# Four small edits to a layered decoder kernel: zero products at the start, a hand-over on VectorE, attention's scale by token, and the final norm

## The chip, the cores and the metric

The kernel runs on one core of one Trainium2 chip. The metric is the device time of one execution in microseconds (us), the median of the runs of a kernel. One execution was also taken by the hardware profiler; every row below is from it.

## The reference

A decoder trunk of two layers over x (256 tokens, 1024 features), float32. What is computed:

```python
def rms_norm(x, w, eps=1e-6):
    y = x * rsqrt(mean(x * x, axis=-1) + eps)
    return y * w

def swiglu(x, w_gate, w_up, w_down):          # 1024 -> 2816 -> 1024
    return (silu(x @ w_gate) * (x @ w_up)) @ w_down

for i in range(2):
    h = h + 0.5 * swiglu(rms_norm(h, norm_ff1[i]), ...)
    hn = rms_norm(h, norm_mix[i])
    if i == 0:   h = h + concat([ssd_mixer(...), rglru_mixer(...)]) @ hyb_w_out
    else:        h = h + diff_attention(hn, w_qkv, lq1, lk1, lq2, lk2, subln_w, w_o, lambda_init, cos, sin)
    h = h + 0.5 * swiglu(rms_norm(h, norm_ff2[i]), ...)
return rms_norm(h, final_norm)
```

Differential attention has 8 heads of two halves of 64 features; q and k get a partial rotation, each head makes two causal softmaxes, and its weights are the first minus lam times the second, where lam = exp(lq1.lk1) - exp(lq2.lk2) + lambda_init.

## The kernel before

All activations lie feature-major: a tile is 128 features by 256 tokens, and h has eight of them. The program is six phases written one after the other (`PHASES`): feed-forward, hybrid mixer, feed-forward, feed-forward, attention, feed-forward. There is no scheduler: each engine's order is written out by hand in functions such as `att_tensor`, `att_scalar` and `att_vector`, and semaphores link them. Where a phase has steps, the lists `after` (TensorE) and `todo` (ScalarE, VectorE) say behind which pair of weight blocks a small task stands.

Every matrix is multiplied in split precision. A weight block (128 output features by 1024 or 1408 inputs, 512 or 704 KB) is loaded by SyncE's queue into one of four slots of `raw` (`load`, L169), ScalarE rounds it to the high part `whi` (`split_hi`, L180), VectorE subtracts to get the remainder `wlo` (`split_lo`, L185), and TensorE multiplies with both (`multiply`, L196 to L200; `multiply_wide`, L212 and L215). The activations `xn` are split the same way: ScalarE rounds (`residual_hi`, L280) and VectorE makes the remainder (`residual_lo`, L289). A load into a slot waits until the remainder of the block that was in it is made. Two blocks are a pair; `convert_hi` and `convert_lo` do a pair.

A norm's scale by token isn't applied to xn: only its weight is. Squares of h are summed over the tiles by GpSimd (`residual_square`, L313 to L320), summed over features by a product with ones (`token_sums`, L337), rooted on ScalarE (`token_rms`, L347, function Sqrt), inverted on VectorE over 256 columns (`token_scale`, L351), and multiplied into the results later. ScalarE's functions sit in tables: where the function changes to one of another table (Sqrt, Exp, Silu), a table load is put ahead of the activation.

Places of the change:

- **Start.** While the input and the first weights are loaded, TensorE makes `WARM` = 11 products of zeros (L1671) that nobody reads.
- **Hand-over.** A phase returns its last two residual steps as the list `before`; the next phase calls one ahead of each of its first two pairs on each engine. A residual step adds a product to h (L357, or L540 and L542 in a feed-forward phase) and makes the remainder of xn for it (L289). After attention each step is two tiles.
- **Attention.** Behind the second pair, TensorE sums the products for lambda (`lambda_sums`, L1293) and turns the scale by token from a row to two columns with two products (`scale_to_tokens`, L1298). ScalarE then makes Exp for lambda (`lambda_exp`, L1430), copies the scale (`take_scale`, L1446) and reads out the first pair of q and k (`take_qk`, L1453). TensorE's third pair takes the bank of the first. SyncE then copies rotated rows (`turn`, L1272), ahead of later weight loads in its queue; VectorE rotates (`rope`, L1551 to L1560), and TensorE makes the scores (`scores`, L1309 and L1313).
- **End.** The final norm: ScalarE writes h times the norm's weight into `fin` (L278), VectorE multiplies `fin` by the scale (L1701), four times 128x512, and SyncE stores each.

The hybrid mixer already has a norm whose scale goes by columns: sums with one column of ones (`group_sums`), a root on 128x2 (L880), a reciprocal on 128x2 (L1090), and a product of the broadcast column with the identity that spreads it over all partitions again (`group_scale`, L766).

## Time and profile before

| | us |
|---|---|
| median of three runs | 1093.44 (1093.12 to 1094.49) |
| the profiled execution, its own time | 1091.18 |
| its span | 1089.0 |
| TensorE, products (PE) busy | 1056.4, 97% |
| VectorE (DVE) busy | 814.0, 75% |
| ScalarE (ACT) busy | 608.7, 56% |
| GpSimd (POOL) busy | 104.4, 10% |
| mean granted clock of TensorE | 0.984 of full |

The span runs from the first instruction to the last; the execution's own time has 2.2 us around it. [...] PEld is the weight load of a product, which overlaps the product before. One float32 product is two records. [...]

### The profile page before, as it was taken

The numbers are of one execution on the slowest core, as the hardware profiler recorded it, in microseconds if no ns is written. First come the engines' busy times: TensorE is split into PE (matmuls) and PEld (weight loads), VectorE is DVE, ScalarE is ACT, GpSimd is POOL, SyncE is SP. The second block draws the span as 40 slices with busy tenths as digits, with TensorE's granted clock in tenths as the row PEclk, the third lists the DMA queues.
The fourth block names the chain that finished last, engine by engine and source line by source line (L and its number), as shares of the span: only waits on it lengthen the run. The fifth ranks groups of instructions, "written<-read, shape, count | busy, mean of one in ns | idle before, by whom it ended". The sixth has DMA issues, their size and how long they took to land.

```text
span 1089.0 us, 18413 instructions
## 1 busy us (share of the span) xinstructions
PE 1056.4 (97%) x6649; PEld 949.1 (87%) x6649; DVE 814.0 (75%) x1127; ACT 608.7 (56%) x964; POOL 104.4 (10%) x111
## 2 busy tenths in 40 slices
PE   9999999998998999999999999999999989999996
PEld 7888888897888998888888888888899988888885
DVE  6888765799889768887666888766599477888653
ACT  6555544666986445555535555544456746555442
POOL 0200012000131420000111000012000050000011
PEclk9999999998998999999999999999999999999998
DMA  9866676557433556667755666685465445666671
GB/s 254 215 193 193 184 218 177 149 144 210 118 110 107 173 169 192 193 191 209 204 160 157 192 192 192 185 222 164 121 166 161 116 137 173 193 192 200 191 188 39
DMA packets 365601, 189.07 MB, mean 174 GB/s; under 512 B 5840, under 2 KB 364512, under 8 KB 365552
## 3 DMA queue, kind: packets, MB, share of 16 engines
q1 hardware_dynamic: 365296, 187.84, 60.9%
q0 software_dynamic: 256, 0.59, 0.3%
q8 instruction: 29, 0.48, 0.2%
q14 instruction: 20, 0.16, 0.0%
HBM read 186.81 MB, written 1.06 MB: 173 GB/s over the span
## 4 chain that ended last, share of the span: by engine, by line
PE 85%; DVE 9%; ACT 4%; issue 2%; DMA 1%; SPq 0%; DVEq 0%; ACTq 0%
PE psum L212 44%; PE psum L215 23%; PE psum L196 5%; PE psum L200 5%; PE psum L197 4%; DVE wlo L185 3%; DVE arena L953 2%; DVE xn L289 1%; PE psum L1313 1%; ACT whi L180 1%; DMA raw<-in_ffn_gate 1%; DVE arena L941 0%; DVE arena L1037 0%; ACT xn L280 0%; DVE arena L1043 0%
## 5 line engine op out<-in xcount | busy, mean ns | idle before, releaser
L185 DVE TENSOR_TENSOR wlo<-raw,whi 128x1024 fp32r<-128x1024 f32 (+1 forms) x324 | 424.1, 1329 | 67.6 <-ACT whi L180 66.3
L180 ACT ACTIVATE whi<-raw 128x1024 fp32r<-128x1024 f32 (+1 forms) x322 | 351.7, 1113 | 28.5 <-PE psum L200 21.9
L212 PE MATMUL psum<-xn,whi 128*128 128x512 f32 x1408 | 356.1, 394 | 4.9 <-DVE xn L289 4.0
L212 PEld LDWEIGHTS psum<-xn,whi 128*128 128x128 f32 x1408 | 254.5, 190 | 52.6 <-DVE xn L289 5.6
L215 PEld LDWEIGHTS psum<-xn,wlo 128*128 128x128 f32 x1408 | 192.2, 190 | 13.7
L215 PE MATMUL psum<-xn,wlo 128*128 128x256 f32 x1408 | 196.4, 282 | 0.0
L212 PE MATMUL psum<-hid,whi 128*128 128x512 f32 x704 | 171.8, 391 | 0.0
L212 PEld LDWEIGHTS psum<-hid,whi 128*128 128x128 f32 x704 | 128.1, 189 | 24.0
L196 PE MATMUL psum<-xn,whi 128*128 128x256 f32 x480 | 125.2, 296 | 3.0 <-ACT arena L1453 2.2
L197 PE MATMUL psum<-xn,whi 128*128 128x256 f32 x480 | 122.2, 290 | 0.0
L196 PEld LDWEIGHTS psum<-xn,whi 128*128 128x128 f32 x480 | 95.3, 199 | 7.1 <-issue 3.1
L433 ACT ACTIVATE arena<-arena 128x256 f32<-128x256 f32 x88 | 36.9, 419 | 111.8 <-DVE arena L484 111.8
L215 PEld LDWEIGHTS psum<-hid,wlo 128*128 128x128 f32 x704 | 92.9, 191 | 4.9
L197 PEld LDWEIGHTS psum<-xn,whi 128*128 128x128 f32 x480 | 95.5, 199 | 0.2
L215 PE MATMUL psum<-hid,wlo 128*128 128x256 f32 x704 | 94.4, 282 | 0.0
L280 ACT ACTIVATE xn<-h,vec 128x256 fp32r<-128x256 f32 x48 | 23.3, 505 | 122.7 <-DVE h L542 101.4
L437 ACT ACTIVATE hid<-arena 128x256 fp32r<-128x256 f32 x88 | 36.8, 418 | 88.6 <-DVE arena L489 88.6
L494 DVE TENSOR_TENSOR hid<-arena,hid 128x256 f32 (+1 forms) x88 | 37.4, 425 | 59.8 <-ACT hid L437 59.8
L200 PE MATMUL psum<-xn,wlo 128*128 128x256 f32 x480 | 69.2, 288 | 0.0
L313 POOL TENSOR_TENSOR sumsq<-h 128x256 f32<-128x256 f32 x6 | 4.6, 765 | 626.1 <-DVE h L542 496.2
L200 PEld LDWEIGHTS psum<-xn,wlo 128*128 128x128 f32 x480 | 64.1, 198 | 0.0
L484 DVE TENSOR_TENSOR arena<-arena,rb 128x512 f32<-128x512 f32 x88 | 60.9, 692 | 3.1
(204 smaller groups left out, 991.4 us busy)
## 6 DMA issues: line engine op xcount, KB each, us to landing
raw<-in_ffn_gate SPq DMA_DIRECT2D x88, 512.0 KB, 3.8
raw<-in_ffn_up SPq DMA_DIRECT2D x88, 512.0 KB, 3.9
raw<-in_ffn_down SPq DMA_DIRECT2D x64, 704.0 KB, 4.8
raw<-in_hyb_w_in SPq DMA_DIRECT2D x36, 512.0 KB, 4.4
raw<-in_dif_w_qkv SPq DMA_DIRECT2D x24, 512.0 KB, 4.2
raw<-in_hyb_w_out SPq DMA_DIRECT2D x16, 512.0 KB, 4.4
raw<-in_dif_w_o SPq DMA_DIRECT2D x8, 512.0 KB, 4.1
hid<-cs_rows SPq DMA_DIRECT2D x4, 512.0 KB, 6.1
```

The costliest lines, as they stand in the source:

```text
L180: act.activation(whi[:, s, 0:k * P], raw[:, s, 0:k * P], ACT.Copy).then_inc(s_whi, 1)
L185: dve.tensor_tensor(wlo[:, s, 0:k * P], raw[:, s, 0:k * P], whi[:, s, 0:k * P].bitcast(F32), ALU.subtract).then_inc(s_wlo, 1)
L196: pe.matmul(acc, hi[:, j, :], x[:, t, 0, :], start=start and j == 0, stop=False)
L197: pe.matmul(acc, hi[:, j, :], x[:, t, 1, :], start=False, stop=False)
L200: mm = pe.matmul(acc, lo[:, j, :], x[:, k0 + j, 0, :], start=False, stop=stop and j == k - 1)
L212: pe.matmul(acc, hi[:, j, :], x[:, t, :, :], start=start and j == 0, stop=False)
L215: mm = pe.matmul(acc[:, T:2 * T], lo[:, j, :], x[:, k0 + j, 0, :], start=False, stop=stop and j == k - 1)
L280: act.activation(xn[:, d, 0, :], h[:, d, :], ACT.Copy, scale=vec[:, w:w + 1]).then_inc(s_xhi, 1)
L433: act.activation(act_g[:, g, :], gu[:, g, 0, :], ACT.Silu).then_inc(s_silu, 1)
L437: act.activation(hid[:, bass.ds(j, 1), 0, :].rearrange("p a t -> p (a t)"), hu[:, g, :], ACT.Copy).then_inc(s_hhi, 1)
L484: dve.tensor_tensor(gu[:, g, :, :], gu[:, g, :, :], rb2, ALU.mult).then_inc(s_gn, 1)
L494: dve.tensor_tensor(v[:, 1, :], hu[:, g, :], v[:, 0, :].bitcast(F32), ALU.subtract).then_inc(s_hlo, 1)
```

## The change

Four parts:

1. TensorE makes six more zero products behind the eleven; the one numbered 12 waits for the third remainder of xn, and so on to the last for the eighth.
2. In each feed-forward phase but the first, VectorE makes the remainder of the first weight block, then the second residual step of the phase before, then the remainders of the second block and of the next pair. It made both remainders of the first pair ahead of that step.
3. In attention `scale_to_tokens` moves from behind the second pair to behind the ninth, and ScalarE's copy of its result from step 2 to step 10. `lambda_exp` no longer waits for it.
4. The final norm: GpSimd leaves the square of the last tile to ScalarE; the sums are made by products with one column of ones, so that they come out as two columns by token; root and reciprocal are of 128x2; two products spread the scale into a PSUM bank, from which VectorE's four final products read it. A Sqrt of a constant is put into the last down projection, at its third tile.

```diff
--- before.py
+++ after.py
@@ -233,10 +238,11 @@
             for b in (2 * pair, 2 * pair + 1)[:blocks]:
                 split_hi(act, b, b % RING, k, b // RING, ring_full)
 
-        def convert_lo(dve, pair, k, hi_of_second=False):
+        def convert_lo(dve, pair, k, hi_of_second=False, between=lambda: None):
 
             b = 2 * pair
             split_lo(dve, b, b % RING, k)
+            between()
             b += 1
             if hi_of_second:
                 s = b % RING
@@ -312,10 +318,10 @@
                 pool.wait_ge(s_stat, n)
                 pool.tensor_tensor(sumsq[:], h[:, d, :], h[:, d, :], ALU.mult).then_inc(s_acc, 1)
                 return
+            if n == len(phases) and d == DT - 1:
+                return
             pool.wait_ge(s_acc, DT * squares_before(n) + d)
             pool.tensor_tensor(sq[:], h[:, d, :], h[:, d, :], ALU.mult).then_inc(s_sq, 1)
-            if n == len(phases) and d == DT - 1:
-                return
             pool.wait_ge(s_sq, (DT - 1) * squares_before(n) + d)
             pool.tensor_tensor(sumsq[:], sumsq[:], sq[:], ALU.add).then_inc(s_acc, 1)
 
@@ -325,20 +331,46 @@
 
         def token_sums(pe, n):
 
-            end = n == len(phases)
             if n:
-                pe.wait_ge(s_acc, DT * (squares_before(n) + 1) - end)
+                pe.wait_ge(s_acc, DT * (squares_before(n) + 1))
                 pe.wait_ge(s_rms, n)
                 if n == 1:
                     pe.wait_ge(s_const, 32)
             else:
                 pe.wait_ge(s_xadd, 3)
                 pe.wait_ge(s_ones, 16)
-            mm = pe.matmul(sums_bank(n), ones, sumsq[:], start=True, stop=not end)
-            if end:
-                pe.wait_ge(s_sq, (DT - 1) * (squares_before(n) + 1))
-                mm = pe.matmul(sums_bank(n), ones, sq[:], start=False, stop=True)
-            mm.then_inc(s_stat, 1)
+            pe.matmul(sums_bank(n), ones, sumsq[:], start=True, stop=True).then_inc(s_stat, 1)
+
+        last_rms, last_scale = small[:, 0:TC], small[:, 2:2 + TC]
+
+        def last_square(act):
+            act.wait_ge(s_h, DT * len(phases))
+            act.wait_ge(s_acc, DT * len(phases) - 1)
+            act.activation(sq[:], h[:, DT - 1, :], ACT.Square).then_inc(s_lsq, 1)
+
+        def last_sums(pe):
+
+            pe.wait_ge(s_acc, DT * len(phases) - 1)
+            pe.wait_ge(s_rms, len(phases))
+            for c in range(TC):
+                pe.matmul(banks[4 + c][:, 0:1], sumsq[:, c * P:(c + 1) * P], ones[:, 0:1], start=True, stop=False)
+            pe.wait_ge(s_lsq, 1)
+            for c in range(TC):
+                mm = pe.matmul(banks[4 + c][:, 0:1], sq[:, c * P:(c + 1) * P], ones[:, 0:1], start=False, stop=True)
+            mm.then_inc(s_lsum, 1)
+
+        def last_root(act):
+            act.wait_ge(s_lsum, 1)
+            act.activation(last_rms, psum[:, 4:4 + TC, 0:1].rearrange("p c t -> p (c t)"), ACT.Sqrt, scale=1.0 / D,
+                           bias=eps[:, 0:1]).then_inc(s_lrms, 1)
+
+        def last_spread(pe):
+
+            pe.wait_ge(s_lrb, 1)
+            for c in range(TC):
+                mm = pe.matmul(banks[6][:, c * P:(c + 1) * P], last_scale[:, c:c + 1].to_broadcast([P, P]), cst("ident"),
+                               start=True, stop=True)
+            mm.then_inc(s_lbc, 1)
 
         def token_rms(act, n):
             act.wait_ge(s_stat, n + 1)
@@ -464,6 +496,8 @@
                     silu(hb + FT - 2 + e, e)
                     hidden_hi(hb + FT - 2 + e, e, FT - 2 + e)
                 else:
+                    if n + 1 == len(phases) and e == 2:
+                        act.activation(small[:, 4:5], eps[:, 0:1], ACT.Sqrt).then_inc(s_table, 1)
                     residual_hi(act, n + 1, e - 2)
                 convert_hi(act, p0 + FT + e, KD)
             return [lambda: residual_hi(act, n + 1, DT - 2), lambda: residual_hi(act, n + 1, DT - 1)]
@@ -502,16 +536,16 @@
                 product(q, g)
                 hidden_lo(q, g, it * 2 + (g - 2))
 
-            for g in range(2):
-                before[g]()
-                if p0 + g == 0:
-                    for d in range(1, DT):
-                        residual_lo(dve, 0, d)
-                    split_lo(dve, 0, 0, DT)
-                    split_lo(dve, 1, 1, DT)
-                    input_sums(dve)
-                else:
-                    convert_lo(dve, p0 + g, DT)
+            before[0]()
+            if n == 0:
+                for d in range(1, DT):
+                    residual_lo(dve, 0, d)
+                split_lo(dve, 0, 0, DT)
+                split_lo(dve, 1, 1, DT)
+                input_sums(dve)
+            else:
+                convert_lo(dve, p0, DT, between=before[1])
+            convert_lo(dve, p0 + 1, DT)
             token_scale(dve, n)
             if n == 0:
                 for g in range(2):
@@ -1293,6 +1327,7 @@
                 pe.matmul(banks[3][:, 0:2], ones[0:64, :], lprod, start=True, stop=True).then_inc(s_lamp, 1)
 
             def scale_to_tokens():
+                pe.wait_ge(s_lame, 1)
                 pe.wait_ge(s_rb, n + 1)
                 for c in range(TC):
                     mm = pe.matmul(banks[3][:, 2 + c:3 + c], rb[:, c * P:(c + 1) * P], ident[:, 0:1], start=True,
@@ -1367,7 +1402,8 @@
                 mm.then_inc(s_ot, 1)
 
             after = {s: [] for s in range(12)}
-            after[1] += [lambda_sums, scale_to_tokens]
+            after[1] += [lambda_sums]
+            after[8] += [scale_to_tokens]
             after[11] += [lambda: outputs_turned(0)]
             for t in range(AH):
                 after[t + 4] += [lambda t=t: weights_turned(t)]
@@ -1426,7 +1462,6 @@
 
             def lambda_exp():
                 act.wait_ge(s_lamp, 1)
-                act.wait_ge(s_rbt, 1)
                 act.activation(lexp, banks[3][:, 0:2], ACT.Exp).then_inc(s_lame, 1)
 
             def exponentials(t):
@@ -1484,7 +1519,8 @@
                                ACT.Copy, scale=wsub).then_inc(s_ohi, 1)
 
             todo = {s: [] for s in range(14)}
-            todo[2] += [lambda_exp, take_scale]
+            todo[2] += [lambda_exp]
+            todo[10] += [take_scale]
             for t in range(AH):
                 todo[t + 2] += [lambda t=t: take_qk(t)]
             for t in range(AH):
@@ -1667,11 +1703,14 @@
         @block.tensor
         def _(pe):
             pe.wait_ge(s_warm, 1)
-            for _ in range(WARM):
+            for i in range(WARM + 6):
+                if i >= WARM:
+                    pe.wait_ge(s_xlo, i - WARM + 3)
                 pe.matmul(banks[7][:, 0:T], rb[:, 0:P], rb[:], start=True, stop=True)
             for n, (kind, i) in enumerate(phases):
                 {"ffn": ffn_tensor, "hyb": hyb_tensor, "att": att_tensor}[kind](pe, n, i)
-            token_sums(pe, last)
+            last_sums(pe)
+            last_spread(pe)
 
         @block.scalar
         def _(act):
@@ -1681,9 +1720,10 @@
             before = [lambda: residual_hi(act, 0, 0), lambda: None]
             for n, (kind, i) in enumerate(phases):
                 before = {"ffn": ffn_scalar, "hyb": hyb_scalar, "att": att_scalar}[kind](act, n, i, before)
-            for left in before:
-                left()
-            token_rms(act, last)
+            before[0]()
+            last_square(act)
+            before[1]()
+            last_root(act)
 
         @block.vector
         def _(dve):
@@ -1695,10 +1735,13 @@
                 before = {"ffn": ffn_vector, "hyb": hyb_vector, "att": att_vector}[kind](dve, n, i, before)
             for left in before:
                 left()
-            token_scale(dve, last)
+            dve.wait_ge(s_lrms, 1)
+            dve.reciprocal(last_scale, last_rms).then_inc(s_lrb, 1)
+            dve.wait_ge(s_lbc, 1)
             for d in range(0, DT, 2):
                 dve.wait_ge(s_fw, d + 2)
-                dve.tensor_tensor(fin[:, d:d + 2, :], fin[:, d:d + 2, :], rb2, ALU.mult).then_inc(s_fin, 1)
+                dve.tensor_tensor(fin[:, d:d + 2, :], fin[:, d:d + 2, :],
+                                  banks[6][:, 0:T].unsqueeze(1).to_broadcast([P, 2, T]), ALU.mult).then_inc(s_fin, 1)
 
         @block.gpsimd
         def _(pool):
```

What this makes of the engines' orders, at the places of which the prediction speaks; a name in brackets is a semaphore that the row waits for. ScalarE in attention, from the high parts of the third pair's weights to the first of the fourth pair's, before:

```order
L180 ACTIVATE whi<-raw 128x1024 [waits s_raw0,s_blk]
L180 ACTIVATE whi<-raw 128x1024 [waits s_raw1,s_blk]
L1430 ACT_TABLE_LOAD [waits s_rbt]
L1430 ACTIVATE small<-psum 128x2 [waits s_lamp]
L1446 ACTIVATE small<-psum 128x2 [waits s_rbt]
L1453 ACTIVATE arena<-psum 128x512 [waits s_blk]
L180 ACTIVATE whi<-raw 128x1024 [waits s_raw2,s_blk]
```

and with the change:

```order
L185 ACTIVATE whi<-raw 128x1024 [waits s_raw0,s_blk]
L185 ACTIVATE whi<-raw 128x1024 [waits s_raw1,s_blk]
L1465 ACT_TABLE_LOAD
L1465 ACTIVATE small<-psum 128x2 [waits s_lamp]
L1488 ACTIVATE arena<-psum 128x512 [waits s_blk]
L185 ACTIVATE whi<-raw 128x1024 [waits s_raw2,s_blk]
```

The table load of Exp has lost its wait, and the copy of the scale (L1446) is gone from here.

VectorE at the hand-over from attention to the last feed-forward phase, before:

```order
L289 SCALAR_TENSOR_TENSOR xn<-h,vec,xn 128x256 [waits s_xhi,s_h] x2
L185 TENSOR_TENSOR wlo<-raw,whi 128x1024 [waits s_whi] x2
L357 SCALAR_TENSOR_TENSOR h<-psum,h 128x256 [waits s_acc,s_blk]
L357 SCALAR_TENSOR_TENSOR h<-psum,h 128x256 [waits s_acc]
L289 SCALAR_TENSOR_TENSOR xn<-h,vec,xn 128x256 [waits s_xhi,s_h] x2
L185 TENSOR_TENSOR wlo<-raw,whi 128x1024 [waits s_whi] x2
L351 RECIPROCAL rb<-rms 128x256 [waits s_rms]
```

and with the change:

```order
L295 SCALAR_TENSOR_TENSOR xn<-h,vec,xn 128x256 [waits s_xhi,s_h] x2
L190 TENSOR_TENSOR wlo<-raw,whi 128x1024 [waits s_whi]
L389 SCALAR_TENSOR_TENSOR h<-psum,h 128x256 [waits s_acc,s_blk]
L389 SCALAR_TENSOR_TENSOR h<-psum,h 128x256 [waits s_acc]
L295 SCALAR_TENSOR_TENSOR xn<-h,vec,xn 128x256 [waits s_xhi,s_h] x2
L190 TENSOR_TENSOR wlo<-raw,whi 128x1024 [waits s_whi] x3
L383 RECIPROCAL rb<-rms 128x256 [waits s_rms]
```

The last residual step (L357, now L389, and L289, now L295) has gone ahead of the second of the remainders (L185, now L190).

TensorE at the end of the program, before:

```order
L215 MATMUL psum<-hid,wlo 128x256 [waits s_wlo]
L215 MATMUL psum<-hid,wlo 128x256 x10
L416 REGISTER_ALU
L416 COMPARE_AND_BRANCH
L337 MATMUL psum<-sumsq,con 128x256 [waits s_rms,s_acc]
L340 MATMUL psum<-sq,con 128x256 [waits s_sq]
```

and with the change:

```order
L220 MATMUL psum<-hid,wlo 128x256 [waits s_wlo]
L220 MATMUL psum<-hid,wlo 128x256 x10
L448 REGISTER_ALU
L448 COMPARE_AND_BRANCH
L356 MATMUL psum<-con,sumsq 128x1 [waits s_rms,s_acc]
L356 MATMUL psum<-con,sumsq 128x1
L359 MATMUL psum<-con,sq 128x1 [waits s_lsq]
L359 MATMUL psum<-con,sq 128x1
L371 MATMUL psum<-con,small 128x128 [waits s_lrb]
L371 MATMUL psum<-con,small 128x128
```

The two products over 256 columns have become four over one column, and two of 128 columns stand behind them.

## Rows read from the trace of the kernel before

**Rows 1.** The page: busy time of each engine, share of the span, instructions.

```profile
PE 1056.4 (97%) x6649; PEld 949.1 (87%) x6649; DVE 814.0 (75%) x1127; ACT 608.7 (56%) x964; POOL 104.4 (10%) x111
```

**Rows 2.** Timeline, the start; columns: start us, us, engine, line, what, [idle before].

```profile
1.24 7.93 PE L1671 MATMUL psum<-rb 128*128 128x256 f32 x22 [1.24 <-DVE rb L1691]
...
6.08 2.52 DVE L289 SCALAR_TENSOR_TENSOR xn<-h,vec,xn 128x256 fp32r<-128x256 f32 x6 [0.71 <-ACT xn L280]
...
9.98 2.12 PE L212 MATMUL psum<-xn,whi 128*128 128x512 f32 x8 [0.81 <-ACT whi L180]
```

**Rows 3.** Stretch, us, zero products: busy (records) PE, PEld; granted clock, DMA share, GB/s.

```profile
7.30:9.00 1.70, 1.70 (x9) 1.31 (x7) 1.00 1.15 293
```

**Rows 4.** Timeline, attention, from pair 1 to pair 2, TensorE and ScalarE.

```profile
778.43 0.38 PE L1293 MATMUL psum<-small,con 64*128 64x2 f32 x2
...
778.74 0.60 PE L1298 MATMUL psum<-con,rb 128*128 128x1 f32 x4
...
779.43 1.28 ACT L1430 ACT_TABLE_LOAD   x1 [4.27 <-PE psum L1298]
...
780.84 0.60 ACT L1453 ACTIVATE arena<-psum 128x512 f32<-128x512 f32 x1
...
781.50 0.39 PE L196 MATMUL psum<-xn,whi 128*128 128x256 f32 x1 [2.15 <-ACT arena L1453]
```

**Rows 5.** Stretch, us: busy (records) PE, PEld, DVE, ACT, POOL; clock, DMA share, GB/s.

```profile
781.50:785.96 4.46, 4.46 (x24) 4.46 (x25) 3.26 (x4) 2.32 (x3) 0.00 (x0) 0.62 0.13 24
...
894.64:898.06 3.42, 3.42 (x11) 2.74 (x10) 1.96 (x2) 0.00 (x0) 0.88 (x1) 0.50 0.55 157
```

**Rows 6.** Timeline, attention, ahead of the scores of head pair 1.

```profile
788.41 1.06 ACT L180 ACTIVATE whi<-raw 128x1024 fp32r<-128x1024 f32 x1 [4.59 <-DMA raw<-in_dif_w_qkv]
...
795.03 0.69 DVE L1560 TENSOR_TENSOR arena<-arena 128x512 f32<-128x512 f32 x1
...
795.97 0.50 PE L1309 MATMUL psum<-arena 128*128 128x384 bf16 x2
```

**Rows 7.** Timeline, hand-over from attention to the last feed-forward phase.

```profile
887.73 3.29 DVE L185 TENSOR_TENSOR wlo<-raw,whi 128x1024 fp32r<-128x1024 f32 x2
...
890.95 0.74 DVE L357 SCALAR_TENSOR_TENSOR h<-psum,h 128x256 f32<-128x256 f32 x2
...
892.55 0.50 PE L212 MATMUL psum<-xn,whi 128*128 128x512 f32 x1 [3.15 <-DVE xn L289]
```

**Rows 8.** Timeline, last residual at the two other hand-overs.

```profile
395.45 0.42 DVE L357 SCALAR_TENSOR_TENSOR h<-psum,h 128x256 f32<-128x256 f32 x1 [1.39 <-PE psum L200]
...
580.45 0.42 DVE L540 SCALAR_TENSOR_TENSOR h<-psum,h 128x256 f32<-128x256 f32 x1 [2.83 <-PE psum L215]
```

**Rows 9.** Timeline, the end, from the last update of h.

```profile
1078.84 0.42 DVE L542 SCALAR_TENSOR_TENSOR h<-psum,h 128x256 f32<-128x256 f32 x1
...
1079.29 0.51 ACT L278 ACTIVATE arena<-h,vec 128x256 f32<-128x256 f32 x1 [7.16 <-DVE h L542]
...
1081.62 1.75 DVE L351 RECIPROCAL rb<-rms 128x256 f32<-128x256 f32 x1 [2.36 <-ACT rms L347]
...
1083.41 2.50 DVE L1701 TENSOR_TENSOR arena<-arena,rb 128x512 f32<-128x512 f32 x4
```

**Rows 10.** Timeline, the hybrid mixer's group norm, small operations.

```profile
335.19 0.15 DVE L1090 RECIPROCAL small<-small 128x2 f32<-128x2 f32 x1
...
335.40 0.71 PE L766 MATMUL psum<-con,small 128*128 128x128 f32 x4 [1.58 <-DVE small L1090]
...
337.83 0.26 ACT L880 ACTIVATE small<-psum,eps 128x2 f32<-128x2 f32 x1 [2.92 <-PE psum L756]
```

**Rows 11.** Timeline, last down projection, ScalarE before its first new tile of h.

```profile
1027.55 0.51 ACT L278 ACTIVATE arena<-h,vec 128x256 f32<-128x256 f32 x1 [2.75 <-DVE h L542]
```

**Rows 12.** Timeline, ScalarE on the delayed slot's next block, and (last) the page's DMA issues.

```profile
403.58 1.06 ACT L180 ACTIVATE whi<-raw 128x1024 fp32r<-128x1024 f32 x1
...
raw<-in_ffn_up SPq DMA_DIRECT2D x88, 512.0 KB, 3.9
```

More of the change, by code:

```diff
@@ L129, in trunk @@
         s_warm = sem("s_warm")
+        s_lsq = sem("s_lsq")
+        s_lsum = sem("s_lsum")
+        s_lrms = sem("s_lrms")
+        s_lrb = sem("s_lrb")
+        s_lbc = sem("s_lbc")
         s_xsq = sem("s_xsq")
```

## The prediction

> **What bounds the kernel now.** I read the page's totals first, then the granted clock by stage, then the chain of waits, and last the timelines of the places that the diff touches. TensorE is busy for 97% of the span [rows 1] and has no wait inside the long feed-forward loops, so an edit there changes the time only by what it does to TensorE. What is left to gain lies in a few holes in TensorE's stream: the start, the third pair of attention, the hand-overs between phases, and the tail after the last product. The four edits sit on four of these places. The sum is made against the profiled execution (1091.18 us, span 1089.0 us), then set on the median of the runs shown, 1093.44 us, which is 2.26 us above it. About 2.2 us (0.2%) is what a measurement of this kernel can tell from no change.
>
> **Start: six more zero products.** The eleven products of zeros end at 9.17 us, and TensorE waits 0.81 us until ScalarE has the first rounded block, at 9.98 [rows 2]. The six new ones wait for remainders of the input, and the last of those is done at 8.60 [rows 2], before the eleventh product ends: no wait holds them, they simply stand in front of the first weight block. A product is two records, and in the last 1.70 us of the old ones 9 records are counted, two of them cut by the edges, so about 0.21 us each [rows 3]. Twelve records are 2.55 us, from 9.17 to 11.72, where work starts at 9.98 today: **+1.7 us**, and nothing takes it back, since TensorE is the bound from there on. [...] I take the row's own case, and for the range 0 to 2. [...]
>
> **Attention: the scale by token later.** Today TensorE makes the sum for lambda (ends 778.81) and then two products that turn the scale to tokens (0.60 us, to 779.34). ScalarE's table load for Exp carries the wait for those two, so it starts only at 779.43 and takes 1.28 us; Exp follows at once, then the read-out of the first pair (0.60 us), and TensorE, which needs that bank, resumes at 781.50 after 2.15 us idle [rows 4]. In the new order the load waits for nothing and runs while ScalarE is idle; Exp waits for the lambda sum alone. The new chain: 778.81, Exp at 778.87, read-out 778.98 to 779.58, TensorE at about 779.6: 1.9 us earlier. [...]
>
> After the hole the clock was at half in most of the next block: 4.46 us at a mean of 0.62 [rows 5], some 2.9 us at the full clock. A shorter hole (0.8 us) may keep it, and TensorE would be 1.6 us further ahead. I do not count that. The scores of the second head pair need VectorE's rotated q and k, which end at 795.72, and TensorE takes them at 795.97 [rows 6]: only 0.25 us of slack. VectorE's chain to there goes through a weight block whose transfer ScalarE waits 4.59 us for [rows 6], and that transfer stands in the queue behind the copies which the first read-out releases. It moves by 1.9 us and no more. So TensorE gains 1.9 + 0.2 here, and the rest turns into a new wait of about 1.4 us ahead of those scores. The two products still have to be made, after the ninth pair, where TensorE is the bound: +0.6 us [rows 4]. Net **-1.5 us**. Ends: -3.1 if VectorE does follow, +0.1 if the new wait itself costs the clock 1.6 us.
>
> **Hand-over on VectorE.** It matters only where VectorE comes late. From attention to the last feed-forward it does: the two remainders of the new phase's first weights run from 887.73 for 3.29 us, and only then the last residual (890.95), for which TensorE sits idle 3.15 us until 892.55 [rows 7]. With the residual between the two remainders it starts half of 3.29 earlier: -1.65 us. At the two other hand-overs VectorE is already idle before the residual, for 1.39 and 2.83 us [rows 8]; there it waits for TensorE, and the edit gives nothing. It delays the second remainder, which VectorE now makes after the residual, 1.6 us after 395.45 (as 890.95 to 892.55), so by 398.5. TensorE's own need of it is covered: two blocks' high parts stand before it. The clock: after the long hole it was at 0.50 for 3.42 us, which is 1.7 us lost [rows 5]. The hole becomes 1.5 us. A hole of 2.15 us was followed by the low clock here [rows 4, 5], one of 0.81 us at the start was not [rows 2, 3]; 1.5 lies midway, so I take half of it, 0.85. Together **-2.5 us**, ends -1.6 and -3.3.
>
> **The end.** Now: last update of h ends 1079.26, then GpSimd's square, a product, the root over 256 columns, the reciprocal at 1081.62 (1.75 us), and the four final products from 1083.41 [rows 9]. New chain from 1079.26: square on ScalarE 0.51 (as the scaling at 1079.29 [rows 9]) to 1079.80; two products of one column, 0.60 as the pair in [rows 4], to 1080.45; root on 128x2, 0.26; reciprocal on 128x2, 0.15; two products that spread it, 0.71 [rows 10]; with 0.04 to 0.06 per hand-over the final products start at 1081.75: **-1.65 us**. They read PSUM now; I take them at their 2.50 us. Ends: -1.0 (0.1 us more for each, half clock in the spread) and -1.9. The root's table load moves into the last down projection, where ScalarE idles 2.75 us before the first new h [rows 11]: 1.28 and a tiny root fit. [...]
>
> **Sum:** +1.7 - 1.5 - 2.5 - 1.65 = -3.95, call it -3.9: 1087.3 for an execution like the profiled one, **1089.5 us** against the median.
>
> **Rivals.** (1) The clock pays twice: VectorE follows in attention (-3.1) and the hand-over keeps the clock (-3.3). Sum +1.7 - 3.1 - 3.3 - 1.65 = -6.4, 1087.0 us. For it: both holes get much shorter. Against it: the 0.25 us of slack. Chance 0.15. (2) The clock is lost again: the new wait ahead of the second scores costs the low clock (+0.1 for the attention edit) and the hand-over too (-1.65); +1.7 + 0.1 - 1.65 - 1.65 = -1.5, 1091.9 us, within 0.2%. For it: low clock has followed each hole from 2.15 us up. Chance 0.12. (3) Slower: the delayed remainder at three hand-overs. The transfer into that block's slot may start only after it, at 398.5 at the first. ScalarE needs the block at 403.58, 5.1 us later, and such transfers land in 3.9 us [rows 12]. From 5.1 us of landing on it is a wait of TensorE, three times over; to eat 3.9 us and 2.2 more each would have to cost 2.0 us, a landing of 7.1 us, and the time is then 1095.7 us or more. Against it: the queue has nothing else in flight there. Chance 0.04. My forecast has 0.69.
>
> **Range and chances.** The forecast's own bounds, taken together but not all at their ends, give -6.0 to -2.2; with most of (1) and (2) the range is 1086.6 to 1091.9, that is -6.8 to -1.5. Faster by over 0.2%: 0.69 + 0.15 = 0.84; within it 0.12; slower 0.04.
>
> **What would show it.** Right: first weight product near 11.6 us; Exp's table load beside TensorE's second pair and a hole under 1 us where 2.15 was; a new wait before the second scores; last residual about 1.65 us nearer to the end of attention's last product; four final products starting 2.5 us after the last h instead of 4.15. Wrong: no new wait at the second scores and a stage shorter by 3 us (rival 1); the low clock right behind either hole (rival 2); ScalarE waiting for raw blocks early in a feed-forward phase (rival 3); a first weight product still at 10 us.

## The result and the profile after

The changed kernel takes 1086.27 us (median of 5 runs, 1084.85 to 1088.00) beside 1093.12 us for the kernel before on the same chip (5 runs, 1091.16 to 1094.49). The ratio is 0.9934, with a 95% interval from 0.9921 to 0.9946: 7.2 us faster by the ratio, between 5.9 and 8.6 (the medians differ by 6.9). Forecast were 1089.5 us and a range down to 1086.6: the sign is right, the gain is nearly twice the forecast, and the time lies 0.3 us outside the range. The profiled execution took 1085.31 us (span 1083.1), 5.9 us less than that of before. Stage by stage the two profiles differ by +1.31 us at the start, -0.18 from there to the hybrid's first product, -0.95 in the hybrid, -1.72 in attention, -3.10 from the last feed-forward's start to its last group of products, and -1.22 at the end. The edits touch nothing in the hybrid: its 0.95 us is a difference of the two executions (see the holding products there).

**The start.** Timeline of the changed kernel: the last twelve records of zero products, the last rounded tiles and remainders of the input, ScalarE's first rounded block and TensorE's first weight product.

```profile
7.64 2.96 PE L1709 MATMUL psum<-rb 128*128 128x256 f32 x12
...
8.39 0.91 ACT L286 ACTIVATE xn<-h,vec 128x256 fp32r<-128x256 f32 x2 [1.31 <-DMA h<-in_xT]
8.93 0.89 DVE L295 SCALAR_TENSOR_TENSOR xn<-h,vec,xn 128x256 fp32r<-128x256 f32 x2 [1.33 <-ACT xn L286]
9.47 0.73 PEld L1709 LDWEIGHTS psum<-rb 128*128 128x128 f32 x4 [0.34 <-DVE xn L295]
...
10.18 1.06 ACT L185 ACTIVATE whi<-raw 128x1024 fp32r<-128x1024 f32 x1 [0.89 <-DMA raw<-in_ffn_gate]
...
11.29 1.89 PE L217 MATMUL psum<-xn,whi 128*128 128x512 f32 x7 [0.69 <-ACT whi L185]
```

TensorE starts 1.31 us later than before [rows 2], about as forecast (near 11.6), but for another reason: it still waits 0.69 us for ScalarE after all seventeen products, and ScalarE waits for the first weights from memory. They came later in this execution: before, the same block was rounded from 8.87 us on.

```profile
8.87 1.06 ACT L180 ACTIVATE whi<-raw 128x1024 fp32r<-128x1024 f32 x1 [0.78 <-DMA raw<-in_ffn_gate]
```

The input came later too: ScalarE waits 1.31 us for its last two tiles, and the zero products, for which the forecast had no wait, wait 0.34 us for the remainders made of them. The number fits, the mechanism doesn't.

**Attention.** ScalarE and TensorE from pair 1 to pair 2, then TensorE at the second head pair's scores.

```profile
775.36 1.28 ACT L1465 ACT_TABLE_LOAD   x1
...
778.61 0.38 PE L1327 MATMUL psum<-small,con 64*128 64x2 f32 x2
779.03 0.17 ACT L1465 ACTIVATE small<-psum 128x2 f32<-128x2 f32 x1 [2.39 <-PE psum L1327]
779.09 0.59 ACT L1488 ACTIVATE arena<-psum 128x512 f32<-128x512 f32 x1
...
779.74 0.38 PE L201 MATMUL psum<-xn,whi 128*128 128x256 f32 x1 [0.75 <-ACT arena L1488]
...
793.83 0.50 PE L1344 MATMUL psum<-arena 128*128 128x384 bf16 x2 [0.94 <-DVE arena L1596]
```

The load no longer waits; TensorE's hole is 0.75 us where it was 2.15 [rows 4], and from the lambda product to the third pair it is 1.13 us instead of 3.07. The second scores now wait 0.94 us where they had waited for nothing [rows 6]: the new wait is there.

**Hand-over from attention.** VectorE, and the wait it ends.

```profile
886.19 1.63 DVE L190 TENSOR_TENSOR wlo<-raw,whi 128x1024 fp32r<-128x1024 f32 x1
887.75 0.74 DVE L389 SCALAR_TENSOR_TENSOR h<-psum,h 128x256 f32<-128x256 f32 x2
...
889.50 0.50 PE L217 MATMUL psum<-xn,whi 128*128 128x512 f32 x1 [1.63 <-DVE xn L295]
```

One remainder, then the residual: the hole is 1.63 us instead of 3.15 [rows 7]. The granted clock by stretch (us, then busy time and instructions of PE, PEld, DVE, ACT, POOL, then clock, DMA share, GB/s) is full after both holes, where it was 0.62 and 0.50 before [rows 5]; at the spread of the last scale it is at the lower level:

```profile
781.50:785.00 3.50, 3.50 (x32) 3.50 (x31) 3.20 (x5) 0.57 (x2) 0.00 (x0) 1.00 0.36 92
889.50:893.00 3.50, 3.13 (x16) 2.54 (x17) 3.50 (x3) 1.49 (x2) 2.75 (x3) 1.00 0.44 131
...
1076.29:1077.50 1.21, 1.21 (x4) 0.93 (x4) 0.00 (x0) 0.00 (x0) 0.00 (x0) 0.50 0.00 0
```

**The end.** Timeline from the last update of h.

```profile
1074.21 0.42 DVE L576 SCALAR_TENSOR_TENSOR h<-psum,h 128x256 f32<-128x256 f32 x1
1074.66 0.42 ACT L349 ACTIVATE sq<-h 128x256 f32<-128x256 f32 x1 [7.16 <-DVE h L576]
...
1075.13 0.61 PE L359 MATMUL psum<-con,sq 128*128 128x1 f32 x4 [1.08 <-ACT sq L349]
1075.78 0.26 ACT L364 ACTIVATE small<-psum,eps 128x2 f32<-128x2 f32 x1 [0.30 <-PE psum L359]
1076.07 0.17 DVE L1739 RECIPROCAL small<-small 128x2 f32<-128x2 f32 x1 [1.44 <-ACT small L364]
1076.29 1.22 PE L371 MATMUL psum<-con,small 128*128 128x128 f32 x4 [0.55 <-DVE small L1739]
1077.55 2.48 DVE L1743 TENSOR_TENSOR arena<-arena,psum 128x512 f32<-128x512 f32 x4 [1.31 <-PE psum L371]
```

From the end of that update to the first scaled tile it is 2.92 us instead of 4.15 [rows 9]. Each step is within 0.1 us of its forecast but the spread: 1.22 us at half clock for 0.71.

The page gives TensorE 1054.3 us of busy time, 97% of the span as before [rows 1]; what changed is too small for the totals to show.

### The profile page after: what moved, and what is told of

It reads as the page before. It is cut to its first block and busy times, and to the rows that moved or that the text cites. A ratio compares the mean times of both kernels' runs of the same rounds, so it can differ in the third digit from the quotient of the medians.

```text
span 1083.1 us, 18454 instructions
## 1 busy us (share of the span) xinstructions
PE 1054.3 (97%) x6669; PEld 947.2 (87%) x6669; DVE 813.7 (75%) x1127; ACT 608.7 (56%) x966; POOL 103.7 (10%) x110
## 5 line engine op out<-in xcount | busy, mean ns | idle before, releaser
L190 DVE TENSOR_TENSOR wlo<-raw,whi 128x1024 fp32r<-128x1024 f32 (+1 forms) x324 | 424.7, 1331 | 66.4 <-ACT whi L185 65.1
L185 ACT ACTIVATE whi<-raw 128x1024 fp32r<-128x1024 f32 (+1 forms) x322 | 351.6, 1113 | 27.7 <-PE psum L205 21.5
L220 PEld LDWEIGHTS psum<-xn,wlo 128*128 128x128 f32 x1408 | 192.1, 190 | 13.7
L514 DVE TENSOR_TENSOR arena<-psum,arena 128x512 f32<-128x512 f32 x88 | 60.2, 684 | 3.5 <-ACT arena L460 3.5
```

What stands on the lines that cost most here:

```text
L185: act.activation(whi[:, s, 0:k * P], raw[:, s, 0:k * P], ACT.Copy).then_inc(s_whi, 1)
L190: dve.tensor_tensor(wlo[:, s, 0:k * P], raw[:, s, 0:k * P], whi[:, s, 0:k * P].bitcast(F32), ALU.subtract).then_inc(s_wlo, 1)
L220: mm = pe.matmul(acc[:, T:2 * T], lo[:, j, :], x[:, k0 + j, 0, :], start=False, stop=stop and j == k - 1)
L514: dve.tensor_tensor(gu[:, g, :, :], wide_parts(g)[0], cor[:, g, :, :], ALU.add).then_inc(s_gu, 1)
```

## The experiments

In the diffs, lines with + are what the experiment has and the kernel it starts from doesn't. Several insert products of a constant by constants into a bank of PSUM that nothing uses at that time; they hold TensorE busy in a hole and end before the awaited event. I call them holding products; in the expectations they are fillers:

```diff
+        def hold(pe, count):
+            for _ in range(count):
+                pe.matmul(banks[7][:, 0:T], ones, con[:, 0:T], start=True, stop=True)
```

### Each part alone, in the kernel before

Each kernel is the one before with that part of the diff and nothing else.

The start: 

> The kernel before with the six more zero products alone. My theory as put in the prediction (they stand in front of the first weight block): slower by 1.7 us, between 0 and 2. Rival 1, from the trace of the changed kernel, where the input and the first weights landed 1.3 us later and TensorE had still to wait for them behind all 17: no change, within 0.5 us. Rival 2, they keep the clock up where it would have fallen: faster by 1 to 2 us.

Attention: 

> The kernel before with attention's part alone. Theory: the third pair starts 1.9 us earlier, the low clock behind it is gone, a new wait of about 1 us stands ahead of the second head pair's scores, the two products cost 0.6 us later; net faster by 1.5 us. Rival (VectorE follows): faster by about 3 us and no new wait.

Hand-over: 

> The kernel before with VectorE's hand-over alone. Theory: TensorE's hole between attention and the last feed-forward phase shrinks by 1.5 to 1.65 us; the low clock behind it, 3.4 us at half, goes with it in this execution or in most of them: faster by 3.1 us where it goes, 1.6 where it stays; the other two hand-overs give nothing.

The end: 

> The kernel before with the final norm alone. Theory: faster by 1.2 us where the clock has fallen before the spreading products (1.22 us for them), by 1.65 where it hasn't (0.7). Rival: the store of the result, not the scale, sets the end, and less than 0.5 us comes through.

Measured against before (ratio, interval, and us of 1093):

| part | ratio | us | interval | forecast |
|---|---|---|---|---|
| start | 0.9994 | -0.7 | -1.6 to +0.3 | +1.7 |
| attention | 0.9987 | -1.4 | -2.6 to -0.2 | -1.5 |
| hand-over | 0.9978 | -2.4 | -3.5 to -1.2 | -2.5 |
| end | 0.9989 | -1.2 | -2.2 to -0.2 | -1.65 |

Three forecast terms lie inside their intervals, which are 2 us wide; the start term has the wrong sign or is nothing, and +1.7 is excluded. The parts add up to -5.7 us. The profiles show why the start misses. In the one with attention's part alone, with eleven products, TensorE waits long for the first weights, and the low clock follows (stretches as above):

```profile
1.24 6.72 PE L1673 MATMUL psum<-rb 128*128 128x256 f32 x22 [1.24 <-DVE rb L1693]
10.81 3.18 PE L212 MATMUL psum<-xn,whi 128*128 128x512 f32 x8 [2.85 <-ACT whi L180]
```

```profile
11.60:15.00 3.40, 3.40 (x12) 2.86 (x11) 2.63 (x3) 3.40 (x6) 0.00 (x0) 0.50 1.11 287
```

The first weight product stands at 10.8 us here, not at 9.98: and in every other profile with eleven products it stands 0.5 to 1.6 us later than in the execution that I had predicted from. So the six extra products stand mostly in idle time.

### The start undone in the changed kernel

```diff
-            for i in range(WARM + 6):
-                if i >= WARM:
-                    pe.wait_ge(s_xlo, i - WARM + 3)
+            for _ in range(WARM):
```

> The changed kernel with 11 zero products again instead of 17 (the other three parts stay). Theory (the six added products bridge the wait for the first weights, which land about 1 us later in most executions than in the one I predicted from): the profile shows TensorE idle 2 to 3 us ahead of its first weight product, at times a low clock at 11 to 13 us, and the kernel is 0 to 1 us slower than the changed one, so 1086.5 to 1087.5. Rival, the prediction's own term (17 products end after the first weights and cost 1.7): about 1.7 us faster than the changed kernel, 1084.6.

Measured: 1085.79 us (1084.35 to 1086.77), ratio 0.9938 (0.9925 to 0.9952), beside 0.9934 of the changed kernel. No difference is resolved. Its profile has a hole of 1.19 us, with the first weight product at 10.47 and no low clock: the clock rose only at 7.4 us there (the zero products' records start 0.43 us apart until then and 0.22 apart behind), so the eleven products themselves lasted to 9.3.

### Are the low clocks paid for? Holding products in two holes of the kernel before

```diff
+                if j == 2:
+                    hold(pe, 4)
                 read_out(pe, p0 + j - 2)
...
+                if n == 5 and t == 6:
+                    hold(pe, 6)
                 pe.wait_ge(s_xlo, DT * n + t + 1)
```

> The kernel before, none of the change's parts, with zero-free filler products (ones by constants, into a bank not in use) put into two holes of TensorE: four ahead of the third head pair's products in attention, six ahead of the seventh product of the feed-forward after attention. Both holes keep their length, since the fillers end before the awaited events. Theory (about half of what the hand-over and the attention part brought is the clock that follows the hole): no low clock at 782 and 895, and each place gives up to 1.7 us, 2 to 3.4 us together, so 1089.7 to 1091. Rival (the low clock there is covered by VectorE's or the weights' chain and only the hole costs): within 0.7 us of the kernel before though the low clock is gone.

Measured: 1090.52 us, ratio 0.9980 (0.9970 to 0.9989), 2.2 us faster (1.2 to 3.3). The low clock is gone at both places:

```profile
781.50:785.90 4.40, 4.08 (x27) 3.53 (x27) 1.60 (x5) 4.28 (x7) 0.00 (x0) 1.00 0.04 7
892.50:896.00 3.50, 2.54 (x11) 1.68 (x10) 3.17 (x6) 2.33 (x4) 2.06 (x3) 1.00 0.70 195
```

but it pays at one only. From the lambda product to the last feed-forward's start the profile has 109.43 us, where before had 109.35: the first scores come 1.5 us sooner, and the second ones wait for VectorE instead and start 17.4 us behind the lambda product, as before (17.5).

```profile
798.04 0.50 PE L1319 MATMUL psum<-arena 128*128 128x384 bf16 x2 [1.22 <-DVE arena L1572]
```

From the last feed-forward's start to its last group of products it has 187.53 us, where before had 189.09: 1.56 us, the clock's price after the hand-over. With the new order but the low clock (hand-over alone) the same stretch is 187.55; with both (the changed kernel) 185.99. So the order's stall and its clock are two terms of 1.5 us each, and they add.

### Holding products in the hybrid's holes

The changed kernel, with 9, 4, 4, 3 and 4 holding products ahead of five waits (third group of x to tokens, heads 8 and 10, first group scale, fifth input of the first output block).

> The changed kernel with filler products into the idle bank 7 in the hybrid's five longest holes of TensorE (9, 4, 4, 3 and 4 of them, waits of 4.9, 2.4, 2.2, 1.6 and 2.0 us). Theory (a stretch of low clock after a hole is paid in full, 1.7 us for 3.4 us): the four stretches from 253 to 342, 17 us long together, go, and up to 8 us with them, less what VectorE's chain takes back as the later waits get longer by what TensorE gains; I expect 3 to 6 us, 1080.5 to 1083.5. Rival (VectorE sets the pace of this stage, so TensorE only waits longer): within 1 us of the changed kernel although the clock stays full. Third (the fillers run late and delay the work behind them): slower by up to 2 us.

Measured: 1084.57 us (1083.77 to 1085.92), ratio 0.9931 (0.9917 to 0.9944): 0.3 us by the ratios, not resolved. The same stretch, holding products first, changed kernel second:

```profile
253.00:342.00 89.00, 81.35 (x626) 75.56 (x625) 80.11 (x109) 71.38 (x124) 18.14 (x10) 1.00 0.50 140
```

```profile
253.00:342.00 89.00, 80.73 (x585) 75.80 (x586) 80.10 (x108) 71.31 (x124) 16.82 (x10) 0.91 0.49 138
```

Nine per cent of clock are back and VectorE's busy time is the same 80.1 us of 89. From the first weight product to the end of the hybrid it is 384.05 us beside 384.14. Against this profile the rival is right: VectorE sets the pace. But the changed kernel's profile was a lucky one; others without holding products take up to 2.1 us longer over the same. Part of that can be read from the clock. From the first product that spreads the group norm's scale (L766, now L800) to the feed-forward's start, each of the twelve profiles without holding products here has a low clock. Where it lasts 3.4 us, the changed kernel's among them, this stretch takes 58.7 us, as with a full clock; where it lasts 6.8 us in all (seven profiles, that of before among them) it takes 59.5 to 59.9. By these profiles one low stretch is covered there, and two are not. The rest of the 2.1 us lies ahead of that point, and I didn't follow it.

### Holding products at the end

```diff
+            hold(pe, 2)
             pe.wait_ge(s_lsq, 1)
...
+            hold(pe, 1)
             pe.wait_ge(s_lrb, 1)
```

> The changed kernel with two filler products ahead of the wait for the last square and one ahead of the wait for the reciprocal at the end. Theory (the spread of the scale takes 1.22 us instead of 0.71 because the clock has fallen by then): the spread takes 0.7, the end 0.5 us earlier, 1085.8. Rival (the fillers themselves lie ahead of the one-column sums' completion or the clock falls all the same): no gain, or up to 0.4 us of loss.

Measured: 1087.62 us (1084.81 to 1088.01), ratio 0.9944 (0.9929 to 0.9958), no gain in the total. The spread took 0.71 us, and from the start of the last group of products to the last step of the chain, the final scaling's start, it is 4.81 us, where the changed kernel has 5.32 and the kernel before 6.54. This profile alone doesn't show that the holding products did it: with the new end and none of them it is 4.81 us too in three of six profiles (the end alone, the holding products in the hybrid, the new order after attention alone) and 4.98 to 5.32 in the other three; with them it is 4.80 or 4.81 in all seven. The profile lost more elsewhere: a hole of nearly the same length at the hand-over (1.66 us) was followed by the low clock this time.

```profile
893.00:896.40 3.40, 3.40 (x12) 2.82 (x11) 3.38 (x3) 0.00 (x0) 1.16 (x1) 0.50 0.43 125
```

### Held everywhere

All holding products of the last two experiments, and three in the hand-over's hole.

> The changed kernel with filler products (ones by constants, into an idle bank) in every hole of TensorE that a low clock followed: the hybrid's five, the one of the hand-over from attention (three ahead of the seventh product) and the two at the end. Theory (in the profiles the low clock costs 1.5 us after attention where it comes, 0.5 at the end and 0 to 2.2 in the hybrid, by chance of the execution; the fillers take the chance away): no low clock between 14 us and the last product, first weight product to last product 1061 us as in the best profile, last product to end 4.8; median 1084 to 1085.5, 1 to 2 us under the changed kernel, and no slower. Rival (what the fillers hold is given back in VectorE's waits): equal to the changed kernel within 0.7 us.

Measured: 1084.66 us (1084.38 to 1084.94), ratio 0.9920 (0.9908 to 0.9933). It was run again beside a later experiment:

> The kernel with held clock and all four parts once more, as the measure for the next one on the same chip: 1084.3 to 1085.2.

Measured again: 1084.49 us (1084.08 to 1084.95), ratio 0.9916. This is the fastest version, 1.7 us under the changed kernel's median by these 11 runs (median 1084.54), and its runs lie within 0.9 us where the changed kernel's lie within 3.2. The repeat's profile does have two low stretches in the hybrid, and the hybrid takes the same 199.1 us as in the first, which has none. The kernel also makes a better instrument: in it single parts show in a few runs.

### Hand-over at the other phases, the square, a late start

> The changed kernel with VectorE's new order between the first block's remainder and the second at the one hand-over from attention alone; at the other three it is again as before. Theory (there TensorE waits for the last sum of its own product, not for VectorE's queue): nothing moves, from the feed-forward's start at 395.4 to the next at 580.4 it stays 185.0 us, total within 0.7 us of the changed kernel. Rival (the new order there wins what the prediction left out): slower by 0.5 to 1.5 us.

Measured: 1086.59 us, ratio 0.9939 (0.9927 to 0.9951), as the changed kernel; with the new order gone from the two other hand-overs (there are two, not three), from the feed-forward's start behind the hybrid to the next it is 184.98 us, where both before and after have 185.0, and on to attention's first product 370.45 in all three. The new order is worth nothing there. (This profile too has the low clock after attention.)

> The changed kernel with the last tile's square taken by GpSimd again instead of ScalarE; one-column sums, root and spread as changed. The square lasts 0.42 us on ScalarE (row of the changed kernel) and TensorE waits 1.08 us for it; before, it waited 1.23 us for GpSimd's. Theory (the square on ScalarE is the smaller half of what the end gained): last product to end grows from 5.3 by 0.15 to 0.9 us, so 1086.4 to 1087.2. Rival (the columns and the table load bring it all): no change of the end.

Measured: 1086.19 us, ratio 0.9937 (0.9924 to 0.9950). TensorE waits 1.33 us for the square, not 1.08:

```profile
1077.11 0.61 PE L361 MATMUL psum<-con,sq 128*128 128x1 f32 x4 [1.33 <-POOL sq L323]
```

Last group of products to the final scaling is 5.05 us, beside 4.81 with ScalarE's square and the clock at full: the square is worth 0.24 of the end's 1.7 us.

> The changed kernel with eight zero products more (25), so that they surely end after the first weights are ready. They take 0.43 us each at full clock: the last ends at about 14 us instead of 10.6, the first weight product starts 2.7 to 3.4 us later than the first weights allow. Theory (a later start of TensorE is paid one to one, as the prediction's first term had it, and only its size was off): 2.5 to 3.4 us slower than the changed kernel, 1089 to 1089.7. Rival (VectorE's and ScalarE's conversions or the weights' DMAs pace the first blocks, so part of it is made up): slower by under 1.5 us.

Measured: 1089.60 us (1087.58 to 1092.54), ratio 0.9966 (0.9956 to 0.9977), 3.3 us over the changed kernel by the medians. The profiled execution is the fastest of the ten, with the earliest rise of the clock of all profiles (4.13 us): its first weight product is at 13.36, 2.1 us behind the changed kernel's, and its time 2.3 us behind. In this pair a late start is paid in full. Eight of the other nine runs are 1.0 to 5.0 us above it; that in them the clock rose later, and so the work started later, is likely but not shown. The forecast's reasoning from "TensorE starts later" to "the kernel ends later" was sound; what failed was when TensorE could have started and what its wait costs.

### The parts undone where the clock is held

Each is the kernel held everywhere (1084.54 us in 11 runs) with one part of the change undone; where the hole is longer for it, the expectation says how many holding products it has.

> The kernel of the experiment before in which fillers hold the clock everywhere (all four parts, 1084.66 us, spread 0.56), with 11 zero products at the start instead of 17. With the chance of the clock gone elsewhere, the start shows by itself. Theory (bridging pays only where a low clock would follow the gap ahead of the first weight product, 1.35 us in three of six profiles with 11 products): runs fall in two groups, one at 1084.4 to 1084.9 and one at 1085.7 to 1086.3; median 0 to 1.4 above. Rival A (the prediction's term: the 17 products cost time): 0.5 to 1.7 us faster, 1083 to 1084.1. Rival B (the start has no part in it): all within 0.4 us of 1084.66.

Measured: 1084.21 us; the runs are 1084.07, 1084.15, 1084.21, 1085.46 and 1086.54. The slowest is the profiled one:

```profile
11.54 2.18 PE L217 MATMUL psum<-xn,whi 128*128 128x512 f32 x7 [2.88 <-ACT whi L185]
```

```profile
13.00:16.40 3.40, 3.40 (x13) 3.03 (x12) 2.83 (x3) 3.40 (x6) 0.00 (x0) 0.50 0.88 245
```

Two groups, then: three runs 0.3 to 0.5 under 1084.54 and two 0.9 and 2.0 over it. The mean granted clock of each run goes with them: 0.995 in the two slower ones, 0.998 or 0.999 in the three others. Both theory and rival A are partly right, as I read it: the six products cost some 0.35 us where no low clock would have come and save 1 to 2 us where it would. The mean of the five, 1084.89, is 0.4 over that of the 11 runs, 1084.52; with five runs in two groups that isn't resolved.

> The same kernel with held clock, VectorE's hand-over order undone and six fillers instead of three in the hole from attention, so that only the stall differs (3.15 us against 1.63). Theory (the stall is paid one to one): 1.54 us slower, 1086.2, within 0.5. Rival (part of the stall is made up later): slower by under 0.8. The hand-over's other half, the clock, isn't in this number.

Measured: 1086.20 us, 1.66 above. As the theory has it; in the profiles the stretch after the hand-over is 187.53 us beside 186.01.

> The same kernel with held clock and the end undone (one sum product over all rows, GpSimd's square, root of a full row, scale over a row). Theory (last product to last scaled tile 6.54 us in the kernel before, 4.81 with the end changed and the clock held): slower by 1.73, 1086.4, within 0.5. Rival (the prediction's 1.65 holds only as an average, with the falling clock it is 1.2): slower by 1.2 or less.

Measured: 1086.73 us, 2.19 above; in the profiles the end is 6.55 beside 4.80 us, 1.75. The profiled execution, 1086.21, is 1.7 us above that of the repeat, so the profile accounts for it; the other 0.4 of the medians stays open. The two stretches of low clock in this profile's hybrid don't explain it: the repeat has two there as well, and both take 199.1 to 199.2 us over the hybrid.

> The same kernel with held clock and attention's part undone (scale products after the first head pair again), with four fillers in the hole ahead of the third pair's products. Theory (1.4 to 1.7 us between the lambda product and the feed-forward, all of it stall, since the profile with fillers there took 109.4 us as before did): slower by 1.5, 1086.2, within 0.5. Rival (the whole 1.9 us that the table load and the read-out move is paid): slower by 1.9 or more.

Measured: 1087.99 us, 3.3 to 3.5 above, twice what was expected. In the profile the second scores wait 2.15 us and start 18.4 us behind the lambda product, where the kernel before with the same four holding products has 17.4, because ScalarE had to wait 1.84 us for a weight block from memory (0.92 in that kernel and in the one held everywhere):

```profile
791.18 1.06 ACT L185 ACTIVATE whi<-raw 128x1024 fp32r<-128x1024 f32 x1 [1.84 <-DMA raw<-in_dif_w_qkv]
```

So the part was undone once more, without holding products in that hole:

> The kernel with held clock and attention's part undone, this time with no fillers in the hole ahead of the third pair. The last experiment gave 3.3 us where 1.5 was expected, and its profile shows lambda product to feed-forward 110.3 us instead of 109.4, with the weights of the fourth pair's second block landing 1 us later than in the profiles of before. Theory A (that landing is chance, it comes with either order): 1.0 to 2.0 us above the repeat, with single runs up to 3. Theory B (undoing attention's order costs more than TensorE's stall, since the weights behind it are asked for later too): 2.5 to 3.5 above, in all runs.

Measured: 1086.10 us (1085.75 to 1086.51), 1.61 above its repeat on the same chip. Attention's part is worth 1.6 us; lambda product to feed-forward is 109.25 us beside 107.73. That is in theory A's range, but plain chance isn't shown either, since all six runs with the four holding products took 1086.91 or more. The transfer wasn't asked for later: in all profiles with the old order it is issued 6.4 us behind the lambda product, and it took 6.4 us in this one, 5.1 to 5.5 in the six others, that of the kernel before with the same four among them. Whether holding products in this hole lengthen that transfer, or something else did, stays open.

## Why the forecast was off, step by step

**Start, +1.7: the step that failed.** "From 9.17 to 11.72, where work starts at 9.98 today" took the landing of the first weights from one execution. In seven profiles with eleven products the first weight product stands at 9.98 to 11.54 us, and 9.98 is the earliest of all; what I took for the rule was the exception. The other half I left out altogether: I priced the products and not the hole that they fill. In four of these seven profiles (holes of 2.79 to 3.48 us) the low clock follows, at 11 to 13 us; in the three others (0.81 to 2.04 us) it doesn't, and in the thirteen profiles with seventeen or more products it never does. First weight product to the hybrid's first product is 186.3 to 186.4 us with that low clock and 184.8 to 185.0 without: 1.4 us. Taken together, the hybrid's first product stands at 196.6 us on the mean of the seven profiles with eleven products and at 195.9 on that of the twelve with seventeen: 0.7 us gained by the six products, as by the part alone in the runs. Alone the part measured -0.7 (-1.6 to +0.3), in the held kernel -0.4 on the mean, undone in the changed kernel nothing that is resolved. That it gains isn't shown by the runs; that it doesn't cost 1.7 us is. The term was off by about 2 us, most of the 3.2 us between forecast and result. The bounds "0 to 2" allowed no gain, so the range ended too high. No run shows the lower bound, 0, which needs a clock that is full from the first of the products on: in the twenty profiles the records of the zero products start 0.43 us apart until a moment between 4.1 and 7.4 us, and 0.22 apart behind it. That moment, the rise of the clock, differs between executions, and with it the end of the eleven products (7.7 to 9.3 us in the seven profiles) and the hole behind them.

**Attention, -1.5: right, with its mechanism.** Shown: -1.4 alone, -1.6 undone. Table load (1.28 us) beside TensorE's work, 1.9 us less to the third pair, the new wait ahead of the second scores (0.94, forecast 1.4; the scores start 15.2 us behind the lambda product instead of 17.5, so VectorE gained 2.3 us, not 2.1), and the clock there worth nothing because VectorE's chain takes it back (109.43 us with the holding products in the kernel before, 109.35 without). That cover has an end: where the low clock lasted twice as long there, in the hand-over's profile, the stretch took 110.3 us instead of 109.4.

**Hand-over, -2.5: right in both halves, the second by luck.** The stall is 1.5 to 1.7 us (forecast 1.65), the clock 1.5 (1.7). I took half of the clock because 1.5 us lies midway between holes of 0.81 and 2.15 us. That reasoning was weak: the trace of before has a hole of 1.58 us in the hybrid with the low clock behind it. With the short hole the clock stayed full in five of eight profiles; with the long one it fell in all four. That makes -2.5, as forecast and as measured alone (-2.4). The profiled execution of the changed kernel was among the five, and gained 3.1. The zero for the other two hand-overs is shown.

**End, -1.65: right, with the clock as its spread.** In the profiles it is 1.73 where the clock held (the end alone), 1.22 where it had fallen by the spread. In runs it measured -1.2 alone (-2.2 to -0.2) and cost 2.2 undone.

**Sum and rivals.** With the measured terms, -0.5 (between -0.7 and -0.4), -1.5, -2.5 and -1.7, the sum is -6.2, inside the interval of the result (5.9 to 8.6 us faster). Rival 1, the clock paying twice (1087.0 us), has the nearest number and half of the mechanism: it pays at the hand-over, not in attention. Rival 2 did not happen, and nothing shows rival 3: with the new order the stretches from 395 us to attention take 370.45 us as before. The parts measured alone, -5.7, and these terms fall 1.0 to 1.5 us short of 7.2; with intervals of 2 us on each part that is within what the runs can tell, and no missing term is shown.

## What to carry to other kernels

A start time read in one profile is one draw (9.98 to 11.54 us in seven profiles here): before pricing work put ahead of a wait, look in several executions when the wait ends, and price the hole it fills as well as the work. A low clock behind a hole was paid where TensorE was the bound for all of what followed, in the long feed-forward loops: 3.4 us of it cost 1.4 us behind the start and 1.5 behind the hand-over. In attention and in the hybrid VectorE's chain took back one stretch of 3.4 us, but by the profiles with 6.8 us of it about 1 us was paid (110.3 against 109.4 us, 59.5 to 59.9 against 58.7). Products without use in a hole cost nothing that the runs show where they ended in time (1084.54 us over 11 runs, beside 1086.27), and went with narrower runs (within 0.9 us, beside 3.2); but put them in one group at a time, since one such group went with a later transfer that took 6.4 us, where it took 5.1 to 5.5 in the six other profiles with that order.

## What the hardware showed beyond that

- After holes of nearly one length at the hand-over (1.62 to 1.66 us) the granted clock fell in three profiles and stayed at full speed in five, while behind the hybrid's hole of 1.59 us, ahead of its first group scale, it fell in all twelve profiles without holding products. It isn't the length of the hole alone that decides, and one profile doesn't tell.
- The two products of 128 columns (four records) that spread the last scale take 0.71 us at full clock and 1.22 at half, just where nothing can hide them.
- The runs of the changed kernel lie within 3.2 us of each other, those of the kernel with eight holes filled within 0.9 (11 runs). The clock behind holes goes with much of the spread, but not all: two kernels with the clock held and one part undone still spread over 1.4 to 1.8 us.
